# First up stage of a hybrid decoder step: two weight panels multiplied in two halves of the tokens

## The chip, the cores and the metric

One Trainium2 chip, and of it one core. The metric is the time of one execution on the device in microseconds; for several runs it is their median. Durations of single instructions come from one profiled execution of the kernel before.

## The reference, cut to what matters

One layer of a decoder, for 2048 prompt tokens and 32 sample tokens of width 1024. A token-mixing part (four mixers: pooling, convolution with 31 taps, spatial gating in chunks of 128, a short gated convolution) ends in an output projection; then comes a squared-ReLU MLP of width 4096. Both parts are wrapped in norms.

```
o = concatenate([y_a, y_b, y_c, y_d], axis=-1) @ w_out
x = x + rms_norm(o, g_mix_post)
f = rms_norm(x, g_ffn_pre)
f = square(relu(f @ w_up)) @ w_down
x = x + rms_norm(f, g_ffn_post)
```

The 32 sample tokens go through the same layer, with states of earlier tokens as history.

## The kernel before, in words

Every weight panel is 1024 x 256 (PC = 256, K = 8 slices of 128 rows). The products keep float32 accuracy with three matmuls in a rounded format: a weight and an activation are each split into a rounded part (`w_hi`, `act_hi`) and the remainder (`w_lo`, `act_lo`), and `three` (L1747) multiplies hi by hi, hi by lo and lo by hi. ScalarE writes a panel's `w_hi` (`split_hi`, L658, about 1.9 us), VectorE its `w_lo` (`split_lo`, L1104, about 2.3 us); two panels have room at a time (slot `j % 2`), and the split of panel j+2 waits until TensorE has ended panel j.

The list `order` fixes the order of the panels: first the input projection and the mixers for four blocks of 512 tokens (panels I), then per block of tokens four panels of the output projection (O), and for each of four quarters q of the MLP four up panels (U) and four down panels (D). No engine reorders anything: each has its own list of instructions in program order, and semaphores join them. An instruction that waits holds all that is behind it on its engine.

The place of the change is the end of O and the first stage U of block 0 (b = 0, q = 0).

- **After O.** VectorE and ScalarE make the tokens' rows: `o_inverse` (L1432), and per tile of 128 tokens `x2_tile`, `x2_stat` and `f_tile` (L1441, L905, L1452), in the order of `f_of_first` (VectorE L1551, ScalarE L997). TensorE transposes each tile of f in eight transposes of 128 x 128 into two PSUM tiles tr0 and tr1, four each (`transpose_f`, L1961). ScalarE copies each half to `act_hi` (`f_part`, L918, instruction L923), VectorE subtracts to `act_lo` (`f_part`, L1463, instruction L1468). There is one pair of tr tiles, so half hh of tile i waits for `act_hi` and `act_lo` of half hh of tile i-1.
- **Stage U.** For each panel p TensorE multiplies all 512 tokens for each of the two column tiles t: 24 matmuls of 512 columns into one of six PSUM banks (`take_bank`, L2011, by a table made at the start). ScalarE applies ReLU and square (`squared_relu`, L926), VectorE splits the result into `u_hi` and `u_lo` (`u_parts`, L1473). In `u_panel` (L983 and L1522) the split of panel j+2 stands between the two pieces.
- **Sample tokens in stage U.** The rest of the mixers for the 32 sample tokens is spread between the up panels: after panel 0 TensorE does `sample_gating` (L1981) and `sample_pool` (L1991); after panel 2 `sample_mean` (L1997); after panel 3 `sample_var` (L2003). VectorE does `sample_gate` (L1676, which waits for `sample_gating`), `sample_short` and the first six of 31 convolution taps after panel 0 (`sample_taps`, L1650), the other 25 taps (50 instructions) after panel 1, and `sample_centre` after panel 2. ScalarE does `sample_pool_out` (L1050) after panel 0. TensorE's `sample_mean` waits for the last tap.

Of the kernel before, what the change touches and what calls it, by code (L numbers as in the profile page):

```python
# [5 lines left out]
def hybrid_trunk_step(nc, x_prompt, x_sample, state_pool, state_conv, state_short, g_mix_pre, g_mix_post,  # L6
# [11 lines left out]
    P = 128  # L18
# [4 lines left out]
    K = D // P  # L23
# [3 lines left out]
    N1 = 512  # L27
    NB = SEQ // N1
    CH = P
    NCH = N1 // CH  # L30
# [48 lines left out]
    bank_of, wrote, freed, turn = {}, [0] * NRING, [0] * NRING, 0  # L79
    for j in range(J2, NPAN):  # L80
        kind, b, q, p = order[j]
        n_banks = 2 * len(halves(b)) if kind == "U" else len(token_banks(b))
        for i in range(n_banks):
            bank = turn % 4 if j < J2 + NP else (turn - 2 * NP + 4) % NRING
# [15 lines left out]
    with ctx:  # L100
# [6 lines left out]
        def sem(name):  # L107
            return ctx.enter_context(nc.semaphore(name))
# [7 lines left out]
        w_hi = sb("w_hi", [P, 2, K, PC], f32r)  # L116
        w_lo = sb("w_lo", [P, 2, K, PC], f32r)
# [20 lines left out]
        act_hi = sb("act_hi", [P, K, NX], f32r)  # L138
        act_lo = sb("act_lo", [P, K, NX], f32r)
# [90 lines left out]
        mm = [pb(f"mm{i}") for i in range(NRING)]  # L230
# [103 lines left out]
        bank_done = [sem(f"bank_done{i}") for i in range(NRING)]  # L334
# [16 lines left out]
        f_hi = sem("f_hi")  # L351
        f_lo = sem("f_lo")
# [1393 lines left out]
        def _(pe):  # L1746
            def three(out, whi, wlo, xhi, xlo, k):  # L1747
                PE.matmul(out, whi, xhi, start=(k == 0), stop=False)  # L1748
                PE.matmul(out, whi, xlo, start=False, stop=False)  # L1749
                return PE.matmul(out, wlo, xhi, start=False, stop=(k == K - 1))  # L1750
# [4 lines left out]
            def wait_weights(j):  # L1755
                if j in part_no:
                    pe.wait_ge(part_full[j % 2], 32 * part_no[j])
                else:
                    pe.wait_ge(lo_ready, split_no[j])
# [126 lines left out]
            for b in range(NB):  # L1886
                for jj in range(NI):
                    j, s = NI * b + jj, jj % 2
                    wait_weights(j)
                    for t in range(2):  # L1890
                        bank = mm[2 * s + t]
# [4 lines left out]
                        if jj != VV:  # L1896
# [3 lines left out]
                            c = slice(t * P, (t + 1) * P)  # L1900
                            for k in range(K):
                                last_mm = three(bank[:, :], w_hi[:, s, k, c], w_lo[:, s, k, c],
                                                act_hi[:, k, 0:N1], act_lo[:, k, 0:N1], k)
# [5 lines left out]
                        else:  # L1909
                            for half in range(2):  # L1910
                                n = 2 * t + half
                                r = slice(n * P, (n + 1) * P)
                                for k in range(K):
                                    last_mm = three(bank[:, half * PC:(half + 1) * PC], act_hi[:, k, r],
                                                    act_lo[:, k, r], w_hi[:, s, k, :], w_lo[:, s, k, :], k)
# [8 lines left out]
                    if b == 0:  # L1924
# [6 lines left out]
                        for k in range(K):  # L1931
                            last_mm = three(mm[4 + s][0:NS, 0:PC], act_hi[:, k, N1:NX], act_lo[:, k, N1:NX],
                                            w_hi[:, s, k, :], w_lo[:, s, k, :], k)
# [27 lines left out]
            def transpose_f(b, i):  # L1961

                m = no(b, i)
                _, t0, n = tiles_of(b)[i]
                pe.wait_ge(f_ready, m + 1)
                for hh in range(2):
                    if m == 0:
                        pe.wait_ge(rootc_ready, 2 * NB)
                    else:
                        pe.wait_ge(f_hi, 2 * (m - 1) + hh + 1)  # L1970
                        pe.wait_ge(f_lo, 2 * (m - 1) + hh + 1)
                    if m == NCH:
                        pe.wait_ge(smp_rc, 2)
                        pe.wait_ge(smp_s, 2)
                    for kk in range(4):
                        k = 4 * hh + kk
                        last = PE.transpose(tr[hh][:, kk * P:kk * P + n], f_sb[0:n, m % 2, k * P:(k + 1) * P],  # L1977
                                            ident[0:n, 0:n])
                    last.then_inc(f_tr, 1)

            def sample_gating():  # L1981
                for hh in range(2):
                    pe.wait_ge(f_hi, 2 * (NCH - 1) + hh + 1)
                    pe.wait_ge(f_lo, 2 * (NCH - 1) + hh + 1)
                pe.wait_ge(s_wS, 16 * NB_S)
                pe.wait_ge(smp_v, 6)
                pe.wait_ge(sx_copied, 5)
                gating(NB, lambda t, h, ci: tr[1][h * HEAD:(h + 1) * HEAD, t * NS:(t + 1) * NS], 1,
                       lambda ci, c: vs_n[:, c], lambda i: sgu_wS[:, i, :], smp_sgu)

            def sample_pool():  # L1991
                pe.wait_ge(smp_d, 4)
                for t in range(2):
                    PE.matmul(tr[0][:, t * NS:(t + 1) * NS], wpool[:, t, :], pool_ds[:, t, :], start=True, stop=True)\
                      .then_inc(smp_pool, 1)
# [15 lines left out]
            def take_bank(j, i):  # L2011
                bank, done, free = bank_of[j, i]
                if done == 1:
                    pe.wait_ge(first_use[bank], 2 * NB)
                else:
                    pe.wait_ge(bank_free[bank], free)
                return bank

            for j in range(J2, NPAN):
                kind, b, q, p = order[j]  # L2020
                s = j % 2
                wait_weights(j)
                if kind == "U":
                    if q == 0 and p == 0:
                        pe.wait_ge(f_hi, 2 * no(b, len(tiles_of(b))))
                        pe.wait_ge(f_lo, 2 * no(b, len(tiles_of(b))))
                    i = 0
                    for t in range(2):
                        c = slice(t * P, (t + 1) * P)
                        for c0, c1 in halves(b):  # L2030
                            bank = take_bank(j, i)
                            for k in range(K):
                                last_mm = three(mm[bank][:, 0:c1 - c0], w_hi[:, s, k, c], w_lo[:, s, k, c],
                                                act_hi[:, k, c0:c1], act_lo[:, k, c0:c1], k)
                            last_mm.then_inc(bank_done[bank], 1)
                            i += 1
                else:
                    hi, lo = (act_hi, act_lo) if kind == "O" else (u_hi, u_lo)
                    for i, bank_tiles in enumerate(token_banks(b)):
                        bank = take_bank(j, i)  # L2040
                        for h, (tile, t0, n) in enumerate(bank_tiles):
                            for k in range(K):
                                if kind == "O" and p == 0 and k == 0:
                                    pe.wait_ge(mix_lo, no(b, tile) + 1)
                                if kind == "D" and p == 0 and i == 0 and h == 0:
                                    pe.wait_ge(u_lo_ready, u_no(b, q, k, len(halves(b))))
                                last_mm = three(mm[bank][0:n, h * PC:(h + 1) * PC], hi[:, k, t0:t0 + n],
                                                lo[:, k, t0:t0 + n], w_hi[:, s, k, :], w_lo[:, s, k, :], k)
                            if h == len(bank_tiles) - 1:
                                last_mm.then_inc(bank_done[bank], 1)  # L2050
                            if kind == "D" and q == Q - 1 and b < NB - 1:

                                if (p, tile) == (1, 3):
                                    transpose_f(b + 1, 0)
                                if (p, tile) == (2, 1):
                                    transpose_f(b + 1, 1)
                                if (p, tile) == (2, 3):
                                    transpose_f(b + 1, 2)
                                if (p, tile) == (3, 1):
                                    transpose_f(b + 1, 3)  # L2060
                                if (p, tile) == (3, 3) and b == NB - 2:
                                    transpose_f(b + 1, NCH)
                if kind == "O" and b == 0:
                    if p == 1:
                        gating_of(NB - 1)
                        mean_of(NB - 1)
                    if p == 2:
                        var_of(NB - 1)
                    if p == NP - 1:
                        for i in range(NCH):  # L2070
                            transpose_f(0, i)
                if kind == "U" and b == 0 and q == 0:
                    if p == 0:
                        sample_gating()
                        sample_pool()
                    if p == 2:
                        sample_mean()
                    if p == 3:
                        sample_var()
# [30 lines left out]
```

## Time and profile before

| | us |
|---|---|
| median of 3 runs | 2253.71 (2250.71 to 2255.56) |
| profiled execution | 2254.39 |
| its span | 2252.6 |
| TensorE busy | 2140.2 (95%) |
| VectorE busy | 1082.7 (48%) |
| ScalarE busy | 753.9 (33%) |
| start of O's last matmul | 527.59 |
| start of U's first matmul | 566.82 |
| start of `sample_mean` | 605.42 |

The span is the part of the profiled execution that the profile covers. All times of single instructions count from its start. A row of the timeline gives start, duration, engine, line, operation, what it writes from what, and how many instructions of the kind follow each other; in brackets stands how long the engine was idle before it, and what ended that. Matmuls overlap one another in such rows, so their pace is read from start to start.

### The profile page before, as it was taken

To read this page: it belongs to the slowest core of one execution; us is meant where nothing else is said; L and a number is where in the kernel's file an instruction comes from. 1 tells how busy PE (TensorE), PEld (TensorE's weight loads), DVE (VectorE), ACT (ScalarE), POOL (GpSimd) and SP (SyncE) were. 2 spreads that over 40 slices of the span, in tenths; PEclk is the share of its full clock that TensorE was granted. 3 is DMA by queue.
4 is the path that set the end of the run, shared out by engine and by line. 5 is a ranking of instruction groups with operands and counts; after the bars stand their busy time and mean duration, and the time that the engine had idled before them with its cause. 6 is when DMAs were issued, how large, how long until landed. Compare 5 with 4: busy or idle time off the path is not lost.

```text
span 2252.6 us, 33025 instructions
## 1 busy us (share of the span) xinstructions
PE 2140.2 (95%) x14425; PEld 1942.3 (86%) x14425; DVE 1082.7 (48%) x1400; ACT 753.9 (33%) x1157; POOL 115.8 (5%) x205
## 2 busy tenths in 40 slices
PE   6999999994999999999999999999999989999996
PEld 5887777784798898989899898989889989999996
DVE  3687776866523334553333336433334553324343
ACT  4423232234332223443322334332324442313131
POOL 2011111110000000000000000000000000000000
PEclk9999999997999999999999999999999999999998
DMA  7754646553132333444232244533233443222221
GB/s 247 274 201 166 214 169 206 191 179 127 58 113 94 94 96 129 140 150 141 94 94 94 94 132 155 173 102 96 94 94 115 135 133 114 93 76 94 76 75 61
DMA packets 186084, 291.88 MB, mean 130 GB/s; under 512 B 6127, under 2 KB 162452, under 8 KB 177732
## 3 DMA queue, kind: packets, MB, share of 16 engines
q1 hardware_dynamic: 160244, 167.76, 23.5%
q0 software_dynamic: 24656, 120.96, 15.3%
q8 instruction: 114, 1.87, 0.4%
q10 hardware_dynamic: 1040, 1.05, 0.1%
q14 instruction: 30, 0.25, 0.0%
HBM read 247.24 MB, written 42.80 MB: 129 GB/s over the span
## 4 chain that ended last, share of the span: by engine, by line
PE 69%; issue 18%; DVE 6%; ACT 4%; DMA 3%; POOL 0%; POOLq 0%; ACTq 0%; DVEq 0%
PE mm L1748 22%; PE mm L1749 22%; PE mm L1750 22%; DVE w_lo L1111 2%; ACT w_hi L666 1%; DMA mixc<-mixT_scratch 1%; DMA x_in<-in_x_prompt 1%; PE tr L1753 1%; DVE conv L1155 1%; PE tr L1774 1%; PE tr L1977 0%; PE mm L1808 0%; DVE o_sb L1450 0%; DMA gpre<-in_norm_mix_pre 0%; DVE conv_s L1659 0%
## 5 line engine op out<-in xcount | busy, mean ns | idle before, releaser
L1111 DVE TENSOR_TENSOR w_lo<-raw,w_hi 128x2048 fp32r<-128x2048 f32 x152 | 348.4, 2292 | 698.6 <-ACT w_hi L666 698.6
L1748 PE MATMUL mm<-act_hi,w_hi 128*128 128x512 f32 (+1 forms) x1728 | 634.5, 367 | 11.3 <-DVE act_lo L1468 6.0
L1750 PE MATMUL mm<-act_hi,w_lo 128*128 128x512 f32 (+1 forms) x1728 | 631.0, 365 | 0.0
L1749 PE MATMUL mm<-act_lo,w_hi 128*128 128x512 f32 (+1 forms) x1728 | 630.8, 365 | 0.0
L1748 PE MATMUL mm<-w_hi,u_hi 128*128 128x256 f32 (+1 forms) x2176 | 603.2, 277 | 1.5
L1750 PE MATMUL mm<-w_hi,u_lo 128*128 128x256 f32 (+1 forms) x2176 | 600.9, 276 | 0.0
L1749 PE MATMUL mm<-w_lo,u_hi 128*128 128x256 f32 (+1 forms) x2176 | 600.8, 276 | 0.0
L666 ACT ACTIVATE w_hi<-raw 128x2048 fp32r<-128x2048 f32 x152 | 290.7, 1912 | 581.2 <-PE mm L1750 575.0
L1748 PEld LDWEIGHTS mm<-w_hi,u_hi 128*128 128x128 f32 (+1 forms) x2176 | 398.3, 183 | 4.9 <-DVE u_lo L1484 3.7
L1749 PEld LDWEIGHTS mm<-w_lo,u_hi 128*128 128x128 f32 (+1 forms) x2176 | 398.3, 183 | 1.2
L1750 PEld LDWEIGHTS mm<-w_hi,u_lo 128*128 128x128 f32 (+1 forms) x2176 | 398.3, 183 | 0.7
L1748 PEld LDWEIGHTS mm<-act_hi,w_hi 128*128 128x128 f32 x1728 | 327.6, 190 | 69.4 <-issue 15.1
L1749 PEld LDWEIGHTS mm<-act_lo,w_hi 128*128 128x128 f32 x1728 | 327.7, 190 | 55.6 <-issue 2.4
L1750 PEld LDWEIGHTS mm<-act_hi,w_lo 128*128 128x128 f32 x1728 | 327.2, 189 | 53.8
L1748 PE MATMUL mm<-w_hi,act_hi 128*128 128x256 f32 (+1 forms) x736 | 208.5, 283 | 5.8 <-DVE act_lo L1416 3.8
L1749 PE MATMUL mm<-w_lo,act_hi 128*128 128x256 f32 (+1 forms) x736 | 208.2, 283 | 0.0
L1750 PE MATMUL mm<-w_hi,act_lo 128*128 128x256 f32 (+1 forms) x736 | 206.7, 281 | 0.0
L938 ACT ACTIVATE square<-mm 128x512 f32<-128x512 f32 (+1 forms) x160 | 81.9, 512 | 262.1 <-PE mm L1750 262.1
L1155 DVE SCALAR_TENSOR_TENSOR conv<-g_ext,cst,conv 128x512 f32<-128x512 f32 x240 | 163.0, 743 | 0.7 <-ACT conv L789 0.7
L1482 DVE CAST u_hi<-square 128x512 fp32r<-128x512 f32 (+1 forms) x160 | 59.9, 374 | 192.2 <-ACT square L940 192.2
L1748 PEld LDWEIGHTS mm<-w_hi,act_hi 128*128 128x128 f32 (+1 forms) x736 | 131.4, 179 | 8.1 <-issue 4.6
L1749 PEld LDWEIGHTS mm<-w_lo,act_hi 128*128 128x128 f32 (+1 forms) x736 | 131.2, 178 | 2.0 <-issue 0.5
(243 smaller groups left out, 1349.3 us busy)
## 6 DMA issues: line engine op xcount, KB each, us to landing
raw<-in_w_ffn_up SPq DMA_DIRECT2D x64, 1024.0 KB, 5.4
raw<-in_w_ffn_down SPq DMA_DIRECT2D x64, 1024.0 KB, 5.2
w_hi<-whi_scratch POOLq DMA_DIRECT2D x24, 1024.0 KB, 5.2
w_lo<-wlo_scratch POOLq DMA_DIRECT2D x24, 1024.0 KB, 7.9
raw<-in_w_out SPq DMA_DIRECT2D x16, 1024.0 KB, 5.2
whi_scratch<-w_hi POOLq DMA_DIRECT2D x8, 1024.0 KB, 8.6
wlo_scratch<-w_lo POOLq DMA_DIRECT2D x8, 1024.0 KB, 10.9
mixc<-mixT_scratch POOLq DMA_DIRECT2D x16, 512.0 KB, 5.8
```

The lines of the kernel that those rows point to most:

```text
L666: SC.activation(w_hi[:, s, :, :], raw[:, s, :, :], ACT.Copy).then_inc(hi_ready, 1)
L938: SC.activation(square[:, at % 2, 0:c1 - c0], mm[bank][:, 0:c1 - c0], ACT.Relu).then_inc(bank_free[bank], 1)
L1111: DVE.tensor_tensor(w_lo[:, s, :, :], raw[:, s, :, :], w_hi[:, s, :, :].bitcast(fp32), ALU.subtract)\
L1155: DVE.scalar_tensor_tensor(out=c, in0=g_ext[:, t, k:k + N1], scalar=col("conv_w", 2 * k + t), in1=c, op0=ALU.mult, op1=ALU.add).then_inc(c ...
L1482: DVE.tensor_copy(u_hi[:, k, c0:c1], square[:, at % 2, 0:c1 - c0]).then_inc(u_hi_ready, 1)
L1748: PE.matmul(out, whi, xhi, start=(k == 0), stop=False)
L1749: PE.matmul(out, whi, xlo, start=False, stop=False)
L1750: return PE.matmul(out, wlo, xhi, start=False, stop=(k == K - 1))
L1753: PE.matmul(bank[:, 0:n], headmean[:, :], src, start=True, stop=True).then_inc(done, 1)
L1774: last = PE.transpose(tr[hh][:, kk * P:(kk + 1) * P], x_tile(n)[:, k * P:(k + 1) * P], ident[:, :])
```

## The change

On TensorE alone. After the output projection only tiles 0 and 1 of f are transposed. `first_up` then multiplies panels 0 and 1 for tokens 0 to 255 into four PSUM banks, transposes tiles 2 and 3, and multiplies both panels for tokens 256 to 511 into the other halves of the same banks. A bank is reported as done after its second half. `sample_gating` and `sample_pool` come after panel 1 instead of between panels 0 and 1. ScalarE's, VectorE's and the DMA queues' lists are as they were.

```
+            def first_up(j):
+                h = N1 // 2
+                for c0 in (0, h):
+                    if c0:
+                        for i in range(NCH // 2, NCH):
+                            transpose_f(0, i)
+                    for jj in (j, j + 1):
+                        s = jj % 2
+                        if c0 == 0:
+                            wait_weights(jj)
+                        for t in range(2):
+                            c = slice(t * P, (t + 1) * P)
+                            if c0 == 0:
+                                bank = take_bank(jj, t)
+                                pe.wait_ge(f_hi, 2 * (NCH // 2))
+                                pe.wait_ge(f_lo, 2 * (NCH // 2))
+                            else:
+                                bank = bank_of[jj, t][0]
+                                pe.wait_ge(f_hi, 2 * NCH)
+                                pe.wait_ge(f_lo, 2 * NCH)
+                            for k in range(K):
+                                last_mm = three(mm[bank][:, c0:c0 + h], w_hi[:, s, k, c], w_lo[:, s, k, c],
+                                                act_hi[:, k, c0:c0 + h], act_lo[:, k, c0:c0 + h], k)
+                            if c0:
+                                last_mm.then_inc(bank_done[bank], 1)
             for j in range(J2, NPAN):
                 kind, b, q, p = order[j]
                 s = j % 2
+                if (kind, b, q) == ("U", 0, 0) and p < 2:
+                    if p == 0:
+                        first_up(j)
+                    else:
+                        sample_gating()
+                        sample_pool()
+                    continue
                 wait_weights(j)
...
                     if p == NP - 1:
-                        for i in range(NCH):
+                        for i in range(NCH // 2):
                             transpose_f(0, i)
                 if kind == "U" and b == 0 and q == 0:
-                    if p == 0:
-                        sample_gating()
-                        sample_pool()
                     if p == 2:
                         sample_mean()
```

## Rows read from the trace of the kernel before

**Rows 1.** The page, part 4: the chain that ended last, share by engine.
```profile
PE 69%; issue 18%; DVE 6%; ACT 4%; DMA 3%; POOL 0%; POOLq 0%; ACTq 0%; DVEq 0%
```

**Rows 2.** Timeline of the gap before stage U (start us, us, engine, line, operation).
```profile
559.81 1.29 DVE L1468 TENSOR_TENSOR act_lo<-tr,act_hi 128x512 fp32r<-128x512 f32 x2 [0.63 <-ACT act_hi L923]
560.65 1.94 PE L1977 MATMUL tr<-ident,f_sb 128*128 128x128 f32 x8 [3.83 <-DVE act_lo L1468]
561.77 0.60 ACT L923 ACTIVATE act_hi<-tr 128x512 fp32r<-128x512 f32 x1 [1.51 <-PE tr L1977]
562.40 0.69 DVE L1468 TENSOR_TENSOR act_lo<-tr,act_hi 128x512 fp32r<-128x512 f32 x1
...
565.84 0.69 DVE L1468 TENSOR_TENSOR act_lo<-tr,act_hi 128x512 fp32r<-128x512 f32 x1 [0.16 <-ACT act_hi L923]
...
566.82 0.77 PE L1748 MATMUL mm<-act_hi,w_hi 128*128 128x512 f32 x1 [1.64 <-DVE act_lo L1468]
```

**Rows 3.** Timeline of TensorE at two earlier waits.
```profile
257.17 1.23 PE L1774 MATMUL tr<-ident,raw 128*128 128x128 f32 x8 [1.20 <-DVE act_lo L1144]
260.29 0.77 PE L1748 MATMUL mm<-act_hi,w_hi 128*128 128x512 f32 x1 [1.89 <-DVE act_lo L1144]
...
473.26 0.35 PE L1748 MATMUL mm<-w_hi,act_hi 128*128 128x256 f32 x1 [3.06 <-DVE act_lo L1416]
```

**Rows 4.** Timeline of TensorE, end of up panel 0 and start of panel 1.
```profile
576.29 0.39 PE L1749 MATMUL mm<-act_lo,w_hi 128*128 128x512 f32 x1
...
579.31 0.40 PE L1750 MATMUL mm<-act_hi,w_lo 128*128 128x512 f32 x1
579.63 0.42 PE L1808 MATMUL tr<-sgu_wS,vs_n 32*64 32x32 f32 x8
...
580.45 0.47 PE L1748 MATMUL mm<-act_hi,w_hi 128*128 128x512 f32 x1
```

**Rows 5.** Timeline of TensorE, matmuls of 256 columns in an O and a D panel.
```profile
525.09 0.28 PE L1750 MATMUL mm<-w_hi,act_lo 128*128 128x256 f32 x1
...
527.59 0.27 PE L1750 MATMUL mm<-w_hi,act_lo 128*128 128x256 f32 x1
...
622.03 0.28 PE L1748 MATMUL mm<-w_hi,u_hi 128*128 128x256 f32 x1
...
624.98 0.28 PE L1750 MATMUL mm<-w_hi,u_lo 128*128 128x256 f32 x1
```

**Rows 6.** Timeline of VectorE, ScalarE and TensorE between up panel 0 and `sample_mean`.
```profile
585.02 0.40 DVE L1679 SCALAR_TENSOR_TENSOR gate_s<-tr,cst,bias 128x32 f32<-128x32 f32 x2
...
588.78 0.41 DVE L1482 CAST u_hi<-square 128x512 fp32r<-128x512 f32 x1
...
591.92 1.92 ACT L666 ACTIVATE w_hi<-raw 128x2048 fp32r<-128x2048 f32 x1 [4.37 <-PE mm L1750]
593.87 2.29 DVE L1111 TENSOR_TENSOR w_lo<-raw,w_hi 128x2048 fp32r<-128x2048 f32 x1 [3.95 <-ACT w_hi L666]
596.08 0.42 DVE L1482 CAST u_hi<-square 128x512 fp32r<-128x512 f32 x1
...
597.14 8.22 DVE L1659 SCALAR_TENSOR_TENSOR conv_s<-gs_ext,cst,conv_s 128x32 f32<-128x32 f32 x50
...
605.42 0.63 PE L1753 MATMUL tr<-conv_s,headmean 128*128 128x32 f32 x4 [2.44 <-DVE conv_s L1659]
```

**Rows 7.** Stretches of 1 us: busy times, then granted clock, DMA share, GB/s.
```profile
259.00:260.00 1.00, 0.00 (x0) 0.00 (x0) 1.00 (x2) 0.03 (x1) 0.00 (x0) 0.74 1.14 451
266.00:267.00 1.00, 1.00 (x5) 0.85 (x4) 1.00 (x2) 0.99 (x1) 0.00 (x0) 0.84 1.01 410
474.00:475.00 1.00, 1.00 (x9) 1.00 (x8) 1.00 (x3) 0.00 (x0) 0.88 (x1) 0.76 0.00 0
477.00:478.00 1.00, 1.00 (x7) 1.00 (x6) 0.00 (x0) 0.00 (x0) 0.00 (x0) 0.53 1.03 328
603.00:604.00 1.00, 0.00 (x0) 0.00 (x0) 1.00 (x8) 0.92 (x1) 0.00 (x0) 1.00 0.00 0
```

## The prediction

> **What bounds the kernel now.** The page comes first. The chain that ended last is 69% TensorE, so the end moves by what TensorE loses or gains, unless a later wait swallows it [rows 1]. The change touches one place only, the passage from the output projection to the first up stage, so I read its timeline next. Between the last projection matmul (start 527.59 [rows 5]) and the first up matmul (566.82 [rows 2]) TensorE has only 32 transposes to do. Near the end of that gap the chain per tile of f is: eight transposes, ScalarE's act_hi, VectorE's act_lo, next tile. Tile 1 is in act_hi and act_lo at 561.10 (559.81 + 1.29), tile 3 at 566.53 (565.84 + 0.69), and the first matmul starts 0.29 us behind that [rows 2]. The third thing to see lies downstream. After the up stage's third panel TensorE waits 2.44 us at 605.42 for `sample_mean`'s input, conv_s, and VectorE has no gap from 593.87 until then: w_lo of panel 3, the second piece of u of panel 1, and the 50 taps of the sample rows (8.22 us) [rows 6]. So two chains meet in this stage, and VectorE's is the one that decides at 605.42.
>
> **The start of the multiplications.** `first_up` needs tiles 0 and 1 only. Tile 1 is ready at 561.10, and with the same 0.28 us (566.82 - 566.53, rounded down) the first matmul starts at 561.38 instead of 566.82: -5.44 us. Nothing else holds it: both panels' weights stand before `o_inverse` in VectorE's order, as do the copies that free the four banks, and the two additional banks taken early cost nothing.
>
> **The halved matmuls.** 96 matmuls of 512 columns become 192 of 256, the same columns. 512 columns take 0.2323 us each (13 intervals from 576.29 to 579.31 [rows 4]), so a half should take 0.116. The 256-wide rows lie on both sides: 0.1135 (26 intervals, 622.03 to 624.98) and 0.1190 (21 intervals, 525.09 to 527.59) [rows 5]. 192 times the difference is -0.5 to +0.5 us; I take 0. The first half therefore lasts as long as one panel does now. The cold start is in it: the matmuls begin at half clock, before and after.
>
> **The transposes in the middle.** Tiles 2 and 3 now take 6.17 us from the first transpose (560.65) to the first matmul (566.82), at half clock [rows 2]. They keep their whole chain: tile 3's first transposes wait for tile 2's act_lo, and each act_lo waits for its act_hi. At full clock eight transposes take 1.23 us (257.17 [rows 3]) against 1.94 [rows 2]. Step by step from the first transpose: half a tile 0.62, act_hi (0.60 [rows 2]) at 0.75 to 1.35, act_lo (0.69) to 2.07; tile 3's first four at 2.22, its second four behind the other act_lo at 2.9 to 3.5; act_hi to 4.25, act_lo to 5.0, issue 0.28: 5.25 us. Bounds: 6.17 if the clock is low, and 4.8 if the two transpose groups overlap everything that they can. I take +5.25. VectorE and ScalarE are free then; what stands behind them, the sample windows and the first squared relu, is needed only later.
>
> **What moves past what.** `sample_gating` and `sample_pool` stood between panels 0 and 1 (579.63 to 580.45, with the switch 0.91 us from 579.54 [rows 4]); they now follow panel 1. For TensorE that is a shift, not a cost. Panel 1 ended at about 591.67 (11.15 us behind 580.45, with 0.07 of switch). It now ends at 591.67 - 5.44 + 5.25 - 0.91 = 590.57, and panel 2 starts at 591.5, 0.2 us earlier than now. So the filled gap by itself is worth next to nothing: the chain of tiles 2 and 3 that was waited for ahead of the stage is waited for inside it.
>
> Panel 2's weights are no bound. Panel 0's last bank is done 5.6 us before panel 1's; ScalarE's w_hi and VectorE's w_lo, 591.92 to 596.16 for panel 3 [rows 6], take 4.3, so they end some 1 us before panel 1 does.
>
> **The price is VectorE's order.** Its queue holds, after panel 0's pieces, the sample gate, the short taps and the first ten conv taps, and only behind them panel 1's first piece, panel 3's w_lo, panel 1's second piece and the 50 taps. The first of these waits for `sample_gating`. Now it runs inside panel 1 (585.02), hidden; all that the 50 taps wait for after panel 1 is split_hi and split_lo of panel 3, and they start 5.47 us after panel 1's end (597.14 - 591.67). After the change everything comes behind panel 1's end: 0.7 us until the gating's signal (switch 0.1, eight small matmuls 0.4, signal 0.2, from the steps at 579.63 [rows 4]); 3.76 of gate, short and first taps (585.02 to 588.78); 1.06 of u pieces; 2.21 of w_lo (593.87 to 596.08; its w_hi is ready by then); 1.06 of u pieces (596.08 to 597.14); 8.22 of taps; 0.06 to the matmul [rows 6]. Sum 17.07 us, so `sample_mean` runs at 590.57 + 17.07 = 607.64 against 605.42: +2.2 us. TensorE ends panel 2 at 591.5 + 11.15 = 602.6 and then waits 4.9 us instead of 2.44. From there on every step hangs on the same ones as now (panel 3, the down panels, their weights), so the 2.2 us stay to the end.
>
> **The clock.** In the trace the granted clock falls to 0.50 after such pauses. It fell at 259.5 (the row's 0.74 mixes 1 and 0.50), behind idle times of 1.20 and 1.89 us with eight transposes between, and came back at 266.3 (0.84), 6.0 us after the matmuls had begun at 260.29. It fell at 474.5 (0.76) behind a wait of 3.06 us and came back at 477.9 (0.53). It did not fall in the 2.44 us before 605.42 (1.00 at 603) [rows 3, 7]. The two new waits look like the ones that brought it down: 5.25 us with 2.4 of transposes in it, and 4.9 us with nothing in it. A fall costs half the stretch at low clock: 3.4 / 2 = 1.7 us at 474.5, 6.0 / 2 = 3.0 at 260.3, nothing where it does not fall. I take 1.7 for the wait of 4.9 us, which is longer than each that I compare with, and 1.0 for the middle (1.7 at six chances in ten).
>
> The Trainium skill (TensorE: Matmul & The Clock Gate, "HAM oscillation — how this bites in real kernels") says that each idle stretch long enough to throttle the array makes the next burst start cold again, so that a stage cut up by waits pays the cold start every time. It speaks against this change, which turns one cold start into up to three; the falls at 259.5 and 474.5 agree with it. Without it the same sum would leave the two clock terms out.
>
> **Sum.** Chain +2.2, clock +1.7 and +1.0: +4.9 us on the profiled execution's 2254.39 us (span 2252.6), which is 2259.3. That execution lies 0.7 us over the median of the three runs, 2253.71, so I forecast 2258.6 us, 0.22% slower.
>
> **Rivals.**
> *The clock holds, no slower that can be told (25%).* In both waits the pauses end before the clock falls, as at 603 [rows 7], or the kernel before also loses it at 605 in its other executions. Then only the chain counts: 2253.71 + 2.2 = 2255.9, which is 0.1%. For it: 2.44 us left the clock up. Against it: 3.06 us did not, and the waits here are longer. It decides if the two new waits show 1.00 throughout.
> *Both waits drop the clock, long returns (27%).* 2.2 + 1.7 + 1.7 or, with one return as at 260.29, 2.2 + 1.7 + 3.0: 2259.3 to 2260.6, middle 2260. For it: twice eight transposes with idle time around them are just the pattern at 257 to 260 [rows 3]. Against it: here two groups of transposes fall into the wait and keep TensorE busier.
> *The sample chain does not bind (6%).* If VectorE got through the delayed list in time, the wait at `sample_mean` would stay 2.44 us, everything would move with panel 2's start, and the time would be 2253.71 - 0.2 = 2253.5; with transposes at 4.8 us 2253.0. The order of VectorE's queue speaks against it.
>
> **How the numbers follow.** My forecast has 42%, in a band of 2257.2 to 2259.6. A measurement of this kernel can tell about 0.2% from no change, 4.5 us, so the line is at 2258.2 and runs through my forecast's band. Slower: 0.6 of 42%, and most of the second rival (24%), 0.49. Faster: half of the last rival, 0.03. Same: the rest, 0.48. For the range I take the lowest end that still has the chain's cost with half a microsecond saved on the halved matmuls and a little noise, 2254.8, and the highest with both clock terms and a long return, 2262.0.
>
> **What would show it.** Right: the first 256-wide matmul about 5.4 us earlier after f's first act_hi; 5.2 us between the first transpose of tile 2 and the second half; gating behind panel 1; VectorE without a gap from the gate to the last tap; TensorE idle 4.9 us before `sample_mean`, and a granted clock of 0.50 behind it. Wrong: a wait at `sample_mean` near 2.4 us (the chain is not what I think), a clock of 1.00 after both waits (no clock term), or 256-wide matmuls well away from 0.116 us. The forecast falls if the time is under 2255 or over 2262.

## The result and the profile after

| | before | changed |
|---|---|---|
| median of 20 runs each, us | 2253.78 | 2257.82 |
| lowest to highest | 2250.09 to 2257.92 | 2255.45 to 2262.18 |
| ratio, 95% interval | | 1.0018 (1.0011 to 1.0025) |
| profiled execution, us | 2254.39 | 2257.93 |
| its span, us | 2252.6 | 2256.1 |

The change costs 4.0 us. The page hardly shows it: in the chain that ended last only ScalarE's share differs from [rows 1], 3% for 4%.

```profile
PE 69%; issue 18%; DVE 6%; ACT 3%; DMA 3%; POOL 0%; POOLq 0%; ACTq 0%; DVEq 0%
```

Of the timeline of TensorE in the changed kernel, these rows answer to [rows 2, 4, 6] (L1748 with 128x256 opens a half, L1977 are the transposes, L1808 is the sample gating, L1753 at 608.88 is `sample_mean`, the last row is the first down panel).

```profile
560.21 0.55 PE L1748 MATMUL mm<-act_hi,w_hi 128*128 128x256 f32 x1 [4.42 <-DVE act_lo L1468]
...
574.12 1.04 PE L1977 MATMUL tr<-ident,f_sb 128*128 128x128 f32 x8
...
576.23 1.22 PE L1977 MATMUL tr<-ident,f_sb 128*128 128x128 f32 x8 [1.07 <-DVE act_lo L1468]
...
578.96 0.36 PE L1748 MATMUL mm<-act_hi,w_hi 128*128 128x256 f32 x1 [1.50 <-DVE act_lo L1468]
...
592.05 0.42 PE L1808 MATMUL tr<-sgu_wS,vs_n 32*64 32x32 f32 x8
...
592.87 0.48 PE L1748 MATMUL mm<-act_hi,w_hi 128*128 128x512 f32 x1
...
608.88 1.06 PE L1753 MATMUL tr<-conv_s,headmean 128*128 128x32 f32 x4 [4.62 <-DVE conv_s L1659]
...
623.02 0.36 PE L1748 MATMUL mm<-w_hi,u_hi 128*128 128x256 f32 x1
```

Both new waits are there: 1.07 + 1.50 us of idle time around the transposes in the middle, and 4.62 us ahead of `sample_mean` where 2.44 us stood before. Executions differ by a few microseconds before they reach this stage, so I count from f's first transpose (547.87 before, 546.90 after):

| us from f's first transpose | before | changed | predicted change | measured |
|---|---|---|---|---|
| first matmul of stage U | 18.95 | 13.31 | -5.44 | -5.64 |
| panel 2's first matmul | 43.80 | 45.97 | -0.2 | +2.2 |
| `sample_mean` | 57.55 | 61.98 | +2.2 and the middle's clock | +4.4 |
| first down panel | 69.59 | 76.12 | +4.9 | +6.5 |

The 6.5 us add up by places: -5.64 for the earlier start, +1.10 in the first half (13.91 us against 12.81 for panel 0 before), +4.84 for the middle, +1.87 in the second half with the gating (13.91 against 12.04 from the gating to panel 2 before), +2.26 from panel 2's start to `sample_mean`, and +2.10 from there to the first down panel (14.14 against 12.04).

In these two executions the stage costs 6.5 us, and the spans differ by 3.5: the changed one reached f's first transpose 1.0 us earlier and gained 2.1 behind the stage, places that the change does not touch.

ScalarE and VectorE in the changed kernel, the answer to [rows 6]. VectorE's list runs without a gap from the gate (592.52) to the last tap.

```profile
586.51 1.91 ACT L666 ACTIVATE w_hi<-raw 128x2048 fp32r<-128x2048 f32 x1 [1.65 <-PE mm L1750]
...
588.46 2.29 DVE L1111 TENSOR_TENSOR w_lo<-raw,w_hi 128x2048 fp32r<-128x2048 f32 x1 [2.41 <-ACT w_hi L666]
...
592.52 0.41 DVE L1679 SCALAR_TENSOR_TENSOR gate_s<-tr,cst,bias 128x32 f32<-128x32 f32 x2 [0.70 <-PE tr L1808]
...
597.34 2.29 DVE L1111 TENSOR_TENSOR w_lo<-raw,w_hi 128x2048 fp32r<-128x2048 f32 x1
...
600.60 8.22 DVE L1659 SCALAR_TENSOR_TENSOR conv_s<-gs_ext,cst,conv_s 128x32 f32<-128x32 f32 x50
```

The granted clock in stretches of 1 us (it is the third number from the right, as in [rows 7]). A number between 0.50 and 1 mixes the two levels (1.2 and 2.4 GHz): 0.67 at 565 is two thirds of the stretch at the low one. It rises at 565.7, falls at 579.3 and rises at 582.7, and falls at 606.6 and rises at 613.5. So it was low for 3.4 us of the second half, and for 4.6 us behind `sample_mean` at 608.88.

```profile
565.00:566.00 1.00, 1.00 (x8) 1.00 (x7) 0.00 (x0) 0.00 (x0) 0.00 (x0) 0.67 0.00 0
579.00:580.00 1.00, 1.00 (x6) 1.00 (x7) 0.89 (x4) 0.00 (x0) 0.00 (x0) 0.66 0.00 0
582.00:583.00 1.00, 1.00 (x7) 1.00 (x7) 0.00 (x0) 0.00 (x0) 0.00 (x0) 0.63 0.00 0
606.00:607.00 1.00, 0.00 (x0) 0.00 (x0) 1.00 (x8) 0.97 (x3) 0.00 (x0) 0.81 0.00 0
613.00:614.00 1.00, 1.00 (x5) 0.82 (x4) 0.35 (x3) 0.35 (x2) 0.00 (x0) 0.77 0.57 145
```

### The profile page after: what moved, and what is told of

It is laid out like the page before. It is cut to its first block, busy times and chain, and to the rows that moved or that the text cites. A ratio compares the mean times of both kernels' runs of the same rounds, so it can differ in the third digit from the quotient of the medians.

```text
span 2256.1 us, 33224 instructions
## 1 busy us (share of the span) xinstructions
PE 2142.2 (95%) x14521; PEld 1949.0 (86%) x14521; DVE 1082.7 (48%) x1400; ACT 753.8 (33%) x1157; POOL 115.7 (5%) x205
## 3 DMA queue, kind: packets, MB, share of 16 engines
q8 instruction: 114, 1.87, 0.4%
## 4 chain that ended last, share of the span: by engine, by line
PE 69%; issue 18%; DVE 6%; ACT 3%; DMA 3%; POOL 0%; POOLq 0%; ACTq 0%; DVEq 0%
PE mm L1748 22%; PE mm L1749 22%; PE mm L1750 22%; DVE w_lo L1111 2%; ACT w_hi L666 1%; DMA mixc<-mixT_scratch 1%; DMA x_in<-in_x_prompt 1%; PE tr L1753 1%; DVE conv L1155 1%; DMA raw<-in_w_in 1%; PE mm L1808 0%; DVE o_sb L1450 0%; PE tr L1774 0%; DVE conv_s L1659 0%; DVE act_lo L1468 0%
## 5 line engine op out<-in xcount | busy, mean ns | idle before, releaser
L1748 PE MATMUL mm<-act_hi,w_hi 128*128 128x512 f32 (+2 forms) x1760 | 641.2, 364 | 15.6 <-DVE act_lo L1468 10.3
L1750 PE MATMUL mm<-act_hi,w_lo 128*128 128x512 f32 (+2 forms) x1760 | 637.8, 362 | 0.0
L1749 PE MATMUL mm<-act_lo,w_hi 128*128 128x512 f32 (+2 forms) x1760 | 637.5, 362 | 0.0
L1748 PE MATMUL mm<-w_hi,u_hi 128*128 128x256 f32 (+1 forms) x2176 | 603.2, 277 | 1.5
L1748 PEld LDWEIGHTS mm<-w_hi,u_hi 128*128 128x128 f32 (+1 forms) x2176 | 398.3, 183 | 4.9 <-DVE u_lo L1484 3.7
L1748 PEld LDWEIGHTS mm<-act_hi,w_hi 128*128 128x128 f32 x1760 | 335.4, 191 | 72.6 <-issue 17.9
L1749 PEld LDWEIGHTS mm<-act_lo,w_hi 128*128 128x128 f32 x1760 | 335.2, 190 | 54.2 <-issue 2.4
L1750 PEld LDWEIGHTS mm<-act_hi,w_lo 128*128 128x128 f32 x1760 | 334.5, 190 | 52.3
L1748 PE MATMUL mm<-w_hi,act_hi 128*128 128x256 f32 (+1 forms) x736 | 208.7, 284 | 4.9 <-DVE act_lo L1416 3.8
L1748 PEld LDWEIGHTS mm<-w_hi,act_hi 128*128 128x128 f32 (+1 forms) x736 | 131.4, 178 | 7.4 <-issue 4.6
```

## The experiments

Every kernel was timed in five rounds beside the kernel before on the same chip; the ratios are against it. The expectations weigh four explanations. A: the gating's new place delays VectorE's list, and that is the price. B: the loss is in the halves themselves, the middle wait and its clock. C, formed after e2: panels 0 and 1 now end close together, VectorE's work for both falls due at once, and TensorE pays for it in the wait before `sample_mean`. D: that wait hides another one that would come next, at the first down panel.

"Stage" is the time from f's first transpose to the first down panel in the kernel's profiled execution: 69.59 us before, 76.12 with the change.

| | edit | ratio (95%) | stage | wait before `sample_mean` |
|---|---|---|---|---|
| e1 | before, gating late | 1.0012 (1.0002 to 1.0022) | 73.44 | 4.61 |
| e2 | change, gating between | 1.0021 (1.0012 to 1.0031) | 76.41 | 3.86 |
| e3 | change, filler before `sample_mean` | 1.0014 (1.0006 to 1.0023) | 73.06 | 0.81 behind the filler |
| e4 | change, filler in the middle | 1.0016 (1.0007 to 1.0025) | 73.82 | 4.62 |
| e5 | before, mean inside panel 3 | 0.9983 (0.9974 to 0.9992) | 67.28 | none |
| e6 | change, mean inside panel 3 | 0.9988 (0.9979 to 0.9997) | 69.14 | none |
| e7 | transposes interleaved, gating between | 1.0001 (0.9992 to 1.0010) | 70.15 | 3.85 |
| e8 | e7 and mean inside | 0.9971 (0.9959 to 0.9982) | 63.59 | none |
| e9 | change again | 1.0023 (1.0013 to 1.0032) | 76.29 | 4.62 |
| e10 | change, both fillers | 1.0005 (0.9996 to 1.0014) | 72.58 | 0.81 behind the filler |
| e11 | e7, panel 0 ends early | 0.9994 (0.9983 to 1.0004) | 68.73 | 2.47 |
| e12 | e11 and mean inside | 0.9967 (0.9953 to 0.9980) | 64.54 | none |

**e1, the move of the gating alone.**

```diff
-                    if p == 0:
+                    if p == 1:
                         sample_gating()
                         sample_pool()
```

> The kernel before, with one part of the change alone: sample_gating and sample_pool after up panel 1 instead of after panel 0. No halves, and all four tiles transposed ahead. Theory A (VectorE's order is the price): TensorE ends panel 1 0.9 us earlier, but VectorE's list from the gate to the last of the 50 taps starts only then and lasts about 16.9 us, so TensorE waits 4.7 to 5.0 us before sample_mean instead of 2.4; chain +2.3 us, and the clock falls in the wait and costs 1.7 to 2.3 more: 3 to 5 us over the kernel before, nearly the whole loss of the change. Rival B (the loss is in the halves: the wait in the middle, its clock, the narrower matmuls): within 1 us of the kernel before, and the wait before sample_mean stays near 2.4 us.

VectorE and TensorE in e1: the gate comes 0.47 us behind the gating at 587.90, the taps end at 604.67, and TensorE has waited 4.61 us.

```profile
588.37 0.41 DVE L1679 SCALAR_TENSOR_TENSOR gate_s<-tr,cst,bias 128x32 f32<-128x32 f32 x2 [6.15 <-PE tr L1808]
...
596.46 8.21 DVE L1659 SCALAR_TENSOR_TENSOR conv_s<-gs_ext,cst,conv_s 128x32 f32<-128x32 f32 x50
...
604.73 0.93 PE L1753 MATMUL tr<-conv_s,headmean 128*128 128x32 f32 x4 [4.61 <-DVE conv_s L1659]
```

The wait is the change's own, within a hundredth of a microsecond, without any halves, and a little under the 4.7 to 5.0 us that were expected. The time, 0.12%, is 2.7 us (0.5 to 5.0), just under the expected 3 to 5. The clock fell here too (0.95 at 604, 0.84 at 608, 0.50 between). So the late gating is enough for the wait.

**e2, the change with the gating back ahead of panel 1's last pieces.**

```diff
                             if c0:
                                 last_mm.then_inc(bank_done[bank], 1)
+                        if c0 and jj == j:
+                            sample_gating()
+                            sample_pool()
...
                         first_up(j)
-                    else:
-                        sample_gating()
-                        sample_pool()
                     continue
```

> The changed kernel, with sample_gating and sample_pool put between the second halves of panels 0 and 1. Theory A: the gate is released 5.6 us earlier, VectorE does it inside panel 1's second half, the wait before sample_mean is back to 2.4 to 2.8 us, and the time comes to between the kernel before and 1.5 us over it (what is left is a fall of the clock in the middle wait). Rival B: no nearer to the kernel before than the change is, some 4 us over it.

Theory A fails here: the wait is 3.86 us, not 2.4 to 2.8, and the time cannot be told from the change's. By time alone explanation B would fit e2 too, but not the wait that e1 made without any halves. The rows of ScalarE, VectorE and TensorE in e2 say why. The gate (593.86) waits for nothing. It stands behind panel 2's w_lo (590.59), which follows ScalarE's split at 588.65, and that follows the end of panel 0. From that split to `sample_mean` 21.6 us pass, VectorE idle for none of them once it has begun.

```profile
588.65 1.91 ACT L666 ACTIVATE w_hi<-raw 128x2048 fp32r<-128x2048 f32 x1 [1.95 <-PE mm L1750]
...
590.59 2.29 DVE L1111 TENSOR_TENSOR w_lo<-raw,w_hi 128x2048 fp32r<-128x2048 f32 x1 [2.71 <-ACT w_hi L666]
...
593.86 0.41 DVE L1679 SCALAR_TENSOR_TENSOR gate_s<-tr,cst,bias 128x32 f32<-128x32 f32 x2
...
601.96 8.22 DVE L1659 SCALAR_TENSOR_TENSOR conv_s<-gs_ext,cst,conv_s 128x32 f32<-128x32 f32 x50
...
610.23 1.06 PE L1753 MATMUL tr<-conv_s,headmean 128*128 128x32 f32 x4 [3.86 <-DVE conv_s L1659]
```

In the kernel before, panel 0 ends a whole panel ahead of panel 1 (12.1 us, ScalarE's splits at 579.80 and 591.92), and VectorE has time between them. Halved, they end 6.7 us apart in e2 (splits at 588.65 and 595.35), 0.9 us of it the gating that stands between them, and about 5.7 in the change: whatever the place of the gating, all of VectorE's work for both is due at once. That is theory C, which the next runs test. Part of e2's stage is the clock: it was low for 6.0 us of the second half.

**e3, e4 and e10, matmuls that nothing uses in the waits**, so that TensorE does not stand still. They write a bank of panel 2 or 3, which that panel starts anew. This is the edit of e10; e3 has only the last of the two calls, e4 only the first.

```diff
+            def filler(j, n, jw):
+                bank = take_bank(j, 0)
+                wait_weights(jw)
+                for _ in range(n):
+                    PE.matmul(mm[bank][:, 0:256], w_hi[:, jw % 2, 0, 0:P], act_hi[:, 0, 0:256], start=True, stop=True)
...
                         for i in range(NCH // 2, NCH):
                             transpose_f(0, i)
+                            filler(J2 + NP + 2, 8 if i < NCH - 1 else 10, J2 + NP)
...
                     if p == 2:
+                        filler(J2 + NP + 3, 32, J2 + NP + 3)
                         sample_mean()
```

(`jw` is a panel whose weights stand by then.)

> The changed kernel, with 32 matmuls of 256 columns into the bank that panel 3 will start anew, in the wait before sample_mean: extra work that nothing uses. They need 3.8 us, less than the wait of 4.6. If the low clock behind that wait costs time: granted clock 1.00 through the wait, panel 3 takes 11.2 us instead of 13.3, and the time is 1.5 to 2.3 us under the change, 2 to 2.5 over the kernel before. If the clock costs nothing there (the chain alone makes the loss): the same as the change, 4 us over the kernel before.

> The changed kernel, with 8 unused matmuls of 256 columns behind the transposes of tile 2 and 10 behind those of tile 3, in the idle parts of the middle wait. The wait itself stays 4.8 to 5.2 us. If the fall of the clock in the middle is part of the loss: clock 1.00 through it, second halves 11.3 us instead of 13.1, and 1 to 1.7 us under the change in the median, since the fall comes in some executions only. If not: the same as the change, 4 us over the kernel before.

> The changed kernel itself, as the base for the two beside it on the same chip: 2.5 to 5.5 us over the kernel before.

> The changed kernel with unused matmuls in both waits, as in e3 and e4 together (8 and 10 in the middle, 32 before sample_mean). If the falls of the clock are part of the loss: clock 1.00 from the first half to the down panels and 2 to 3.5 us under e9, about 1 over the kernel before. If they cost nothing: the same as e9.

In e10's trace the clock stays at 1.00 in both places:

```profile
580.00:581.00 1.00, 1.00 (x11) 1.00 (x10) 0.85 (x5) 0.00 (x0) 0.00 (x0) 1.00 0.00 0
604.00:605.00 1.00, 1.00 (x11) 1.00 (x10) 1.00 (x8) 1.00 (x2) 0.00 (x0) 1.00 0.00 0
608.00:609.00 1.00, 1.00 (x6) 0.81 (x5) 1.00 (x2) 0.00 (x0) 0.00 (x0) 1.00 0.00 0
```

The stage gets shorter by 3.7 us against e9 although it does more work and waits for the same: 1.5 us in the second half with the gating (12.38 us for 13.90) and 2.1 from `sample_mean` to the first down panel (12.06 for 14.20). The time falls from 1.0023 to 1.0005: about 4 us by the ratios, 4.6 by the medians (2258.1 and 2253.5 us), over the expected 2 to 3.5, of the change's 5 in that comparison. The two intervals just overlap (1.0013 to 1.0014). e3 and e4 alone, at 1.0014 and 1.0016, lie below the change's 1.0018, by less than their intervals can tell. By time alone neither is shown; by their traces each keeps the clock up in its place and shortens the stage, by 3.1 and 2.3 us, of which a part is an earlier return of the clock in the first half.

**e5 and e6, `sample_mean` between the banks of panel 3**, in the kernel before and in the changed one.

```diff
                             last_mm.then_inc(bank_done[bank], 1)
                             i += 1
+                        if (b, q, p, t) == (0, 0, 3, 0):
+                            sample_mean()
...
-                    if p == 2:
-                        sample_mean()
                     if p == 3:
                         sample_var()
```

> The kernel before, with sample_mean between the two banks of panel 3 instead of ahead of it; nothing else. Theory C (what decides behind the halves is VectorE's list between the end of panel 0 and the last tap, and TensorE pays for it in one place only, the wait before sample_mean): the wait of 2.4 us goes, VectorE's taps end under panel 3's first bank, and the time is 2.4 to 3.5 us under the kernel before (a fall of the clock goes with it in some executions). Rival D (the wait hides something else that comes due next, the weights of the first down panel or u_lo of panel 3): under 1 us of gain, with a new wait at the first down panel.

> The changed kernel with the same move of sample_mean. Theory C: the wait of 4.6 us and the low clock behind it (2.2 us) go, and the time is 5 to 7 us under the change and 1 to 3 us under the kernel before; against e5 it is within 2 us. Then the halves by themselves are worth nothing in either direction. Rival D: at most 3 us under the change, with a new wait at the first down panel.

TensorE in e5, then in e6: no idle time stands before `sample_mean`, and no new wait stands at the first down panel.

```profile
609.31 0.53 PE L1753 MATMUL tr<-conv_s,headmean 128*128 128x32 f32 x4
...
615.67 0.36 PE L1748 MATMUL mm<-w_hi,u_hi 128*128 128x256 f32 x1
```

```profile
610.48 0.53 PE L1753 MATMUL tr<-conv_s,headmean 128*128 128x32 f32 x4
...
616.85 0.36 PE L1748 MATMUL mm<-w_hi,u_hi 128*128 128x256 f32 x1
```

e5 is 3.8 us faster than the kernel before (1.8 to 5.9); the 2.44 us of wait that it takes out lie inside that interval, at its lower side. e6 is 2.7 us faster (0.7 to 4.7). The same edit is worth 0.17% without the halves and, by the ratios of e6 and of the change (0.9988 and 1.0018), 0.30% with them, 6.8 us. Rival D falls. With that wait out of the way the time no longer tells whether the halves as written gain or lose (2250.56 and 2251.11 us). In the profiled executions e6's stage is still 1.9 us longer than e5's, with the middle wait and its low clock (0.50 at 581 and 582) in it.

**e7 and e11, the order of the pieces.** e7 takes e2 and puts the transposes into the first half (the first cut is its difference from e2); e11 ends panel 0 early.

```diff
-                    if c0:
-                        for i in range(NCH // 2, NCH):
-                            transpose_f(0, i)
...
                             if c0:
                                 last_mm.then_inc(bank_done[bank], 1)
+                            elif jj == j:
+                                transpose_f(0, NCH // 2 + t)
```

```diff
+                piece(j, 0, 0)
+                transpose_f(0, 2)
+                piece(j, 1, 0)
+                transpose_f(0, 3)
+                piece(j + 1, 0, 0)
+                piece(j, 0, h)
+                piece(j, 1, h)
+                sample_gating()
+                sample_pool()
+                piece(j + 1, 1, 0)
+                piece(j + 1, 0, h)
+                piece(j + 1, 1, h)
```

(`piece(panel, bank, first token)` is the body of the inner loop; the definition of `piece` is left out.)

> The changed kernel, with the transposes of tile 2 behind panel 0's first bank and those of tile 3 behind its second, within the first half, and the sample gating between the second halves of panels 0 and 1. The middle wait of 4.8 us becomes 2.3 us of transposes. Theory C: TensorE ends panel 1 some 3 us earlier than in the kernel before, but panels 0 and 1 still end only 6.5 us apart, VectorE needs 21.5 us from panel 0's end to the last tap where TensorE has 17.7 of work, and the wait before sample_mean is 3.8 to 4.1 us, with a fall of the clock: 0 to 2 us under the kernel before. Theory A as first stated (only the place of the gating is the price): the wait is 2.4 us, 3 us under the kernel before.

> The kernel of e7 with the pieces in another order: panel 0's first half with the transposes in it, one bank of panel 1's first half, then both banks of panel 0's second half, the sample gating, and the other three pieces of panel 1. The same matmuls and transposes, sample_mean at its old place. Panel 0 ends 9.3 us ahead of panel 1 instead of 6.5. Theory C: VectorE's list no longer bunches, the wait before sample_mean is 2.4 to 2.8 us instead of 3.9, sample_mean comes 1.2 to 1.7 us earlier than in e7 when both are counted from f's first transpose, and the time is 1.5 to 3.5 us under the kernel before. If the bunching is not what makes the wait: 3.9 us of wait and the time of e7, that of the kernel before.

TensorE in e7 (gating, `sample_mean`), then in e11 TensorE (gating, panel 2's start, `sample_mean`) and VectorE's w_lo of panel 3, and last two stretches of e11:

```profile
582.88 0.42 PE L1808 MATMUL tr<-sgu_wS,vs_n 32*64 32x32 f32 x8
...
604.63 1.06 PE L1753 MATMUL tr<-conv_s,headmean 128*128 128x32 f32 x4 [3.85 <-DVE conv_s L1659]
```

```profile
578.56 0.42 PE L1808 MATMUL tr<-sgu_wS,vs_n 32*64 32x32 f32 x8
...
588.02 0.39 PE L1748 MATMUL mm<-act_hi,w_hi 128*128 128x512 f32 x1
...
590.23 2.29 DVE L1111 TENSOR_TENSOR w_lo<-raw,w_hi 128x2048 fp32r<-128x2048 f32 x1 [1.38 <-ACT w_hi L666]
...
601.78 0.63 PE L1753 MATMUL tr<-conv_s,headmean 128*128 128x32 f32 x4 [2.47 <-DVE conv_s L1659]
```

```profile
603.00:604.00 1.00, 1.00 (x4) 0.79 (x3) 1.00 (x1) 0.00 (x0) 0.00 (x0) 0.54 0.00 0
606.00:607.00 1.00, 1.00 (x5) 0.82 (x4) 0.24 (x3) 0.35 (x2) 0.00 (x0) 0.75 0.88 188
```

The middle wait is gone in both: all matmuls and transposes from the first half to the gating follow each other. e7 still has 3.85 us of wait and the time of the kernel before, as theory C had it and theory A had not. e11, with the same matmuls and the gating in the same place relative to panel 0, has 2.47, the wait of the kernel before: the bunching is what made the rest. What is left hangs on panel 1's end: VectorE is idle 1.38 us before panel 3's w_lo, as it is in the kernel before (3.95 us, [rows 6]) and not in e7, and from that w_lo to `sample_mean` pass 11.55 us in both (590.23 to 601.78, 593.87 to 605.42). `sample_mean` came only 0.42 us earlier than in e7 where 1.2 to 1.7 were expected (55.13 against 55.55 us from f's first transpose), because in e11's profiled execution the clock came back later in the first half and panel 2 began 0.96 us later; from panel 2's start it is 13.76 against 15.14 us. The time, 0.9994, is 1.4 us under the kernel before, at the edge of what was expected, and its interval holds 1.

e11's trace shows one thing more. Behind its wait of 2.47 us the granted clock fell at 603.1 and came back at 606.5, and `sample_mean` to the first down panel took 13.60 us, against 12.04 in the kernel before, whose wait of 2.44 us left the clock at 1.00. So a wait of this length can cost the clock in one profile and not in another, here 1.6 us.

**e8 and e12, both waits out.** The edits of e7 or e11 with that of e5.

> The kernel of e7 with sample_mean between the two banks of panel 3. Theory C: neither wait is left, the first down panel starts 6 us earlier behind f's first transpose than in the kernel before (63.5 us instead of 69.6), and the time is 5.5 to 8 us under the kernel before, 3 to 4 under e5. Rival D: 3 us or less under the kernel before, with a wait at the first down panel.

> The order of pieces of e11 with sample_mean between the two banks of panel 3. If with both waits gone TensorE is the bound from the first half on, VectorE's earlier list is worth nothing more: 63.3 to 64.0 us from f's first transpose to the first down panel as in e8 (63.59), 5.5 to 7.5 us under the kernel before. If VectorE's list still holds something in e8, this one is 1 us or more faster than e8.

TensorE in e8. There is no idle time in the brackets from 562.21 on.

```profile
562.21 0.55 PE L1748 MATMUL mm<-act_hi,w_hi 128*128 128x256 f32 x1 [4.43 <-DVE act_lo L1468]
...
566.53 1.03 PE L1977 MATMUL tr<-ident,f_sb 128*128 128x128 f32 x8
...
570.26 1.04 PE L1977 MATMUL tr<-ident,f_sb 128*128 128x128 f32 x8
...
605.92 0.53 PE L1753 MATMUL tr<-conv_s,headmean 128*128 128x32 f32 x4
...
612.30 0.36 PE L1748 MATMUL mm<-w_hi,u_hi 128*128 128x256 f32 x1
```

e8 takes 2246.41 us against 2253.75, 0.29% less (0.18 to 0.41), and e12 0.33% less (0.20 to 0.47): both beat both kernels and cannot be told apart. e12's stage is 64.54 us and not the expected 63.3 to 64.0; its clock came back later in the first half (second bank at 19.57 us from the first transpose, 18.61 in e8), and the rest of the two stages is equal to 0.1 us. So behind the first half TensorE is the bound in both. The earlier start is a gain once both waits are out: e8 against e5 is 3.7 us of stage, of which about 0.8 is a return of the clock that came earlier in e8's first half, and each of e8's six times (up to 2248.17) lies below each of e5's eleven (from 2248.90), though the intervals of the two ratios overlap a little.

## Why the prediction was right, step by step

**The whole.** 2258.6 was forecast and 2257.82 measured, +4.9 against +4.0; slower by 0.18%, just under the line of 2258.2 between no change and slower that the prediction drew through its own band. The interval leaves out 1, so with 20 runs of each the loss can be told. That the median came within 0.8 us of the forecast is in part luck: the clock was mis-sized, and another error went the other way, as told below.

**The earlier start** held: -5.64 for -5.44.

**The middle** took 4.84 us from the first transpose to the second half, not 5.25: at the lower bound. Tile 3's first transposes began 2.11 us behind tile 2's, 2.22 by the working, but the two halves of its act_hi and of its act_lo then followed each other without a gap (576.89 to 578.09 and 577.52 to 578.81).

**The halved matmuls** came out at the upper bound, not at 0. In the changed kernel 57 intervals lie between these two rows, 0.1188 us each, against 0.1162 for half of a 512-wide one [rows 4]; that is +0.5 us over 192.

```profile
566.99 0.28 PE L1748 MATMUL mm<-act_hi,w_hi 128*128 128x256 f32 x1
...
573.76 0.28 PE L1748 MATMUL mm<-act_hi,w_hi 128*128 128x256 f32 x1
```

**VectorE's list** was sized well: 16.36 us from the gate to `sample_mean` for 16.37 forecast, and a wait of 4.62 us for 4.9. But the step that carried it, "the price is VectorE's order", named half of the cause. It charged the list to the gating's new place. e1 shows that this is enough, e2 that it is not needed: with the gating back, 3.86 of the 4.62 us remain, since panel 0's late end holds back panel 2's w_lo and everything behind it. The gating alone makes a wait of 4.61 us, the halves alone one of 3.86, both together one of 4.62, for 2.44 before. A reader who had followed the prediction would have mended the gating and gained 0.76 us of wait, and no time that the runs can tell.

**The clock** fell in both waits, as forecast, and was mis-sized. The forecast took 2.7 us, 1.0 for the middle and 1.7 for the wait before `sample_mean`. By the rows of e9 and e10 above the two falls cost 1.5 and 2.1 us, 3.6 together; half of the low stretches of the changed kernel (3.4 and 4.6 us) says 1.7 and 2.3, a little more. The middle was given six chances in ten, but the clock fell there in all five profiles that have this wait without filler (the change, e2, e3, e6, e9). The low clock in the first half also lasted longer than before, 5.5 us (560.21 to 565.7) against 3.3 (566.82 to 570.1), which makes the +1.10 us of that place. This is not the change's doing as far as the traces tell: the same first half had 3.4 us of it in e2 and 5.7 in e9.

**The chain** was put at +2.2 us. Of the 4.43 us by which `sample_mean` came later in the profile, 1.10 and about 1.5 belong to the clock in the two halves, which leaves 1.8. With the clock held up the whole kernel was 0.05% slower (-0.04 to 0.14) in e10, 1.1 us, an interval that holds the 2.2.

So the stage in the profile (+6.5 us) is longer than the forecast (+4.9), and the median (+4.0) is shorter. Why these differ is not fully settled. A likely reason is the second half of the first rival: the kernel before also loses its clock in the wait of 2.44 us in some executions, so its median already carries a part of that price, while its profiled execution carries none. Three things point there. e11's profile shows such a fall behind a wait of 2.47 us. The kernel before has 20 of its 28 times in e5's session above 2251.41 us, the slowest of e5's, where the wait is gone. And outside the stage the profiled execution of the kernel before took 2183.0 us, the thirteen others 2177.5 to 2182.1, 2180.6 on average; taken off the median of 2253.78 with the 1.8 us outside the span, this leaves 71.4 us of stage, an estimate, for the 69.59 of the profile. But no run caught the kernel before itself in such a fall.

The Trainium skill's rule (TensorE: Matmul & The Clock Gate, "HAM oscillation — how this bites in real kernels"), that a burst behind each long enough pause starts cold again, agrees with the traces: low clock behind both waits in the change and in e9, 1.00 behind both filled ones in e10.

**The rivals.** That the clock holds is wrong: it fell in both waits in both profiles of the change. That both fall was right for both profiles of the change, and the price of the two falls, 3.6 us, was nearly its 1.7 + 1.7; its long return of 6.0 us came only in e2's second half. The stage was 6.5 and 6.7 us longer, 1.1 of it the first half's late return, which no rival had. For the median, at 2259.3 and more, it overshot. That the sample chain does not bind is wrong.

## What to carry to other kernels

When work is moved earlier on the busiest engine, look at when its results are complete and not only when it starts: two panels cut into halves and run in turns finish together, and whatever the other engines do for each falls due at once. A wait inside a burst of matmuls is to be priced with the clock that it loses: here a wait of 4.6 us cost 2.1 more, and one of 2.47 cost 1.6. Before filling a gap on TensorE, look for the next place where another engine's list decides, and take that one away first: here a move of one call (e5) gained 0.17%, and only with it the filled gap showed in the time (e7 1.0001, e8 0.9971).

## What the runs showed that had not been expected

The clock came back in the first half after 3.3 us of matmuls in the kernel before and after 5.5 us in the changed one, from the same half clock and the same kind of work; over all fourteen profiles it took 3.1 to 5.7 us. Between e8 and e12, alike up to there, it moved the rest of the stage by 0.96 us. Single executions of one kernel lie up to 8 us apart (2250.09 to 2257.92). A change of 0.2% can't be read from two profiles' spans here, but its places can, when each is counted from a mark near by and the clock of each place is looked at beside it.
